# Borders re-ordered and weight halves paced in a two-block transformer kernel

## What was changed

It moves calls at a dozen borders and paces the splits in between. In a projection of 256 tokens wider than 128 columns, the first half of the block two ahead is split ahead of a block and the second half in its middle; VectorE's own skipping of a block at the cross attention's output goes. The first norm is summed by VectorE alone, and TensorE takes both blocks of the first projection chunk by chunk as the norm gives them. The cross attention gets other banks and a side program with the splits and a load of ScalarE's square root table. The embedding and the first filter matrix of the hyena filter are loaded at the crossing into that layer, and its layers stand earlier in the q, k and v projections. The cross products of the second set move from GpSimd to VectorE; the retention's decay tables, score tiles and scaled outputs move to buffers of their own, with the last gate projections drawn between the heads.

```diff
@@ constants @@
-CROSS = (((3, 1), (4, 2)), (5,), (6,))
+CROSS = (((3, 4, 1), (3, 4, 1)), (5, 2), (6,))
...
-APART = ("a", "c", "na")
+APART = ("a", "c", "x", "na")
...
-ZS, TP = (12288, 4096), 0
+ZS = 12288, 4096
+TP = ((18432, 18944), (11776, 26624)), ((0, 512), (1024, 1536))
...
@@ walk: project_t @@
+            behind, x.behind = x.behind, False
+            paced = T == NT and n > P and not (self.putting_off or crossing or apart)
+            if not behind:
+                self.prepare(ahead, paced or last and hurry)
...
+                if behind and m == 1:
+                    self.prepare(ahead, last and hurry)
+                elif paced and not behind and m == n // P // 2 - 1 and not (last and hurry):
+                    self.prepare(ahead - 1)
+                    self.asked -= 1
...
@@ walk: crossed @@
-        self.prepare(AHEAD)
+        if T > NT:
+            self.prepare(AHEAD)
...
+        if T == NT:
+            self.prepare(AHEAD)
+            x.behind = True
...
@@ crossing, cross_steps @@
-                self.some(lat, 3)
+                self.some(lat, 1 if self.name == "dve" else 2)
...
+            if c == 2 and loads is not None:
+                loads()
...
-            if c == 3:
+            if c == 3 and early:
+                self.prepare(AHEAD, True)
+                self.asked -= 1
+            elif c == 3:
...
@@ first_block @@
+        n0["alone"] = True
...
-        self.norm_apply(n0, self.xl, h, self.cl("norm_mix", 0, 8))
+        self.norm_apply(n0, self.xl, h, self.cl("norm_mix", 0, 8), then=lambda c: c in (2, 4) and self.prepare_behind(c // 2 - 1))
...
@@ next_sums, next_norm @@
+    def next_sums(self, N, ahead):
+
+        if self.name == "dve":
+            self.norm_sums(N)
+        self.prepare(ahead)
+        self.asked -= 1
+        if self.name != "dve":
+            self.norm_sums(N)
+
     def next_norm(self, N, x, pair, beside=iter(()), **kw):
-        self.prepare_beside()
         self.some(beside, 6)
-        self.norm_sums(N)
+        self.next_sums(N, 1)
...
@@ layer_one @@
-        self.pipeline(units, values, 5, put_off=False)
-        self.prepare_beside()
+        self.pipeline(units, values, 4, put_off=False, side=self.beside_cross(l))
         nf = self.norm(("ffn", l), NORM1, NT)
-        run(self.project_t(("o_x", l), self.io["w_o_x"][l], 0, 1024, ox, self.add_x(1.0, nf), group=WIDE, wide=1024, hurry="rounded"))
+        run(self.project_t(("o_x", l), self.io["w_o_x"][l], 0, 1024, ox, self.add_x(1.0, nf), group=WIDE, wide=1024, hurry=True, ahead=1))
         h = self.H1(("h ffn", l))
-        self.prepare_beside(True)
-        self.norm_sums(nf)
+        self.next_sums(nf, 0)
...
-        self.norm_apply(nf, self.xl, h, gain=self.cl("norm_ffn", 8 * l, 8), then=lambda c: c == 3 and self.prepare_beside())
+        self.norm_apply(nf, self.xl, h, gain=self.cl("norm_ffn", 8 * l, 8), then=lambda c: c in (1, 4) and self.prepare_beside(c == 1))
...
@@ beside_cross @@
+    def beside_cross(self, l):
+
+        for k in range(8):
+            if k == 4:
+                self.await_memory_values(l)
+            if k in (4, 6):
+                self.prepare(0, k == 4)
+                self.asked -= 1
+            if k == 5:
+                self.load_roots()
+            if k == 7:
+                self.prepare_beside(True)
+            yield
+
...
@@ even (q na, k na, v na) @@
+            if n == 12:
+                self.filter_layer(0)
...
-            if n in (8, 26):
-                self.filter_layer(n // 26)
+            if n == 3:
+                self.filter_sine(0)
+            if n == 6:
+                self.filter_layer(1)
...
+                self.load_window(h)
+            if n == 24:
+                self.filter_sine(1)
+            if n == 26:
...
+            if n == 2:
+                self.filter_sine(2)
             if n == 5:
-                self.filter_sine(1)
-            if n == 9:
...
@@ hyena_latent part @@
-        for _ in range(11):
-            next(out)
+        if self.name == "dve":
+            self.inverse(0, cat2, ctb)
+            self.inverse(1, cat2, ctb)
+            self.some(out, 14)
+            return out
+        self.some(out, 11)
         self.inverse(0, cat2, ctb)
...
@@ odd @@
         for hd in range(4):
+            if hd in (1, 2):
+                self.decay_end(hd + 1)
             if hd < 3:
                 next(units[hd + 1])
             next(units[hd])
-            part = self.ret_part(hd - 1, add) if hd > 0 else iter(())
-            self.some(part, 20 if hd == 3 else 32)
+            part = self.ret_part(hd - 1, add) if hd > 0 else gates
+            self.some(part, (10, 27, 27, 17)[hd])
...
@@ indexer @@
         for k0, nk in k_groups(0, 8):
+            self.index_twice(l, k0)
             self.prepare(AHEAD)
-            self.index_twice(l, k0)
...
@@ tensor engine: project_t @@
-            fresh = x.norm is not None and k0 == 0 and k0 not in x.waited
+            fresh = x.norm is not None and (k0 == 0 or x.norm == "first") and k0 not in x.waited
...
@@ vector engine: products @@
+            if s:
+                e.tensor_tensor(p1, z1, h1, ALU.mult).then_inc(*self.mark())
+                e.tensor_tensor(p2, z0, h1, ALU.mult).then_inc(*self.mark())
+            else:
+                e.wait_ge(*self.after(("cross", n)))
...
```

More of the change, by code:

```diff
@@ L196, in __init__ @@
         self.norms, self.driver, self.crossing, self.order = None, iter(()), False, (0, 1)
+        self.behind = False
     def hi(self, c, a=0, b=None):
@@ L338, in catch_up, with pipeline @@
             f()
-    def pipeline(self, units, filler=None, per=0.0, newest_first=False, side=None, put_off=True, double=False):
-        live, units, owed = [], list(units), 0.0
+    def pipeline(self, units, filler=None, per=0.0, newest_first=False, side=None, put_off=True, double=False, owed=0.0, first=None):
+        live, units = [], list(units)
         self.putting_off = put_off
@@ L365, in pipeline @@
             live = still + new
+            if first is not None:
+                first()
+                first = None
             if not newest_first:
@@ L587, in first_block, with prepare_behind @@
         return h
+    def prepare_behind(self, ahead):
+        self.prepare(ahead)
+        self.asked -= 1
     def prepare_beside(self, part=False):
@@ L610, in layer_one @@
         kv, mp = 21640, self.memory_pair(l)
-        values = self.project_n(("vx", l), self.io["w_kv_x"][l], 256, 256, mp, 2, lambda nb, m, f: self.keep(f, self.A[:, kv + 512 + m * NT:kv + 768 + m * NT], m % 2), group=(0, 7), ahead=1)
+        values = self.project_n(("vx", l), self.io["w_kv_x"][l], 256, 256, mp, 2, lambda nb, m, f: self.keep(f, self.A[:, kv + 512 + m * NT:kv + 768 + m * NT], 0), group=(0, 7), ahead=0)
         qx, hi, lo = 4096, 5120, 5632
@@ L670, in latent_steps @@
         for c in range(8):
+            if c == 0:
+                self.prepare_beside()
             if c == 1:
@@ L874, in even @@
         BI = 20480
-        run(self.project_t("q na", w, 0, 512, h, lambda m, f: self.normed(f, A[:, QA + m * 512:QA + (m + 1) * 512], self.stat("q gain", 1), sqb, rsb)))
-        self.load_window(h)
+        for n, _ in enumerate(self.project_t("q na", w, 0, 512, h, lambda m, f: self.normed(f, A[:, QA + m * 512:QA + (m + 1) * 512], self.stat("q gain", 1), sqb, rsb))):
+            if n == 12:
+                self.filter_layer(0)
         self.load_filter()
@@ L917, in even @@
         beside = chain(hyena(2, VV), hyena(1, X1))
-        self.pipeline(units, beside, 64 / 20)
+        self.pipeline(units, beside, 64 / 20, owed=-0.5, first=lambda: self.await_projected(rsb))
         run(beside)
@@ L938, in even @@
         self.await_outputs(rings[2])
-        for _ in range(11):
-            next(out)
+        if self.name == "dve":
[4 more added lines that the diff above has]
+        self.some(out, 11)
         self.inverse(0, cat2, ctb)
-        for _ in range(5):
-            next(out)
+        self.some(out, 3)
         self.inverse(1, cat2, ctb)
@@ L974, in odd @@
         gb = self.ring("gate r", SG + 4096, 2, 256)
-        for k, _ in enumerate(self.project_t("g r", w, 4096, 2048, h, lambda m, f: self.silu_out(f, A[:, SG + m * NT:SG + (m + 1) * NT], gb), a=0, b=NT)):
+        gates = self.project_t("g r", w, 4096, 2048, h, lambda m, f: self.silu_out(f, A[:, SG + m * NT:SG + (m + 1) * NT], gb), a=0, b=NT)
+        for k in range(112):
+            next(gates)
             if k == 40:
                 self.decay(0)
+                self.decay_end(0)
             if k == 100:
@@ L1057, in norm @@
         A = self.A
-        return {"name": name, "T": T, "bank": STAT, "first": True, "sq": [A[:, off + k * T:off + (k + 1) * T] for k in range(2)],
+        return {"name": name, "T": T, "bank": STAT, "first": True, "alone": False, "sq": [A[:, off + k * T:off + (k + 1) * T] for k in range(2)],
```

(63 more changed lines are left out.)

77 lines of the change are left out of this document (42 added, 35 removed).

## The program it belongs to

```python
for l in range(DEPTH):                      # first block, 256 tokens
    xn = rmsnorm(x, norm_mix[l])
    (qa, ka, va, qb, kb, vb, qc, kc, vc, qi, ki, wi, gates) = split(xn @ w_in[l])
    o_a = chunk_band_attention(qa, ka, va, rel_bias_a[l])
    o_b = diff_attention(rope(qb), rope(kb), vb, lam, lam_init, subln_b[l])
    o_c = dsa_attention(rope(qc), rope(kc), vc, rope(qi), rope(ki), wi, topk)
    g = sigmoid(gates)
    y = g0 * (o_a @ w_up_a[l]) + g1 * (o_b @ w_up_b[l]) + g2 * (o_c @ w_up_c[l])
    x = x + y @ w_out[l]
    x = x + memory_cross_attention(rmsnorm(x, norm_cross[l]), mem_n, w_q_x[l], w_kv_x[l], w_o_x[l])
    x = x + swiglu(rmsnorm(x, norm_ffn[l]), w_gu[l], w_down[l])
x = rmsnorm(x, final_norm)
for i in range(DEPTH):                      # second block, latent and context
    x = x + 0.5 * mod[2] * swiglu_2(modulate(x, mod[0], mod[1]), ffn_a_in[i], ffn_a_out[i])
    h = modulate(x, mod[3], mod[4])
    o = na_hyena_mixer(h, ...) if i == 0 else retention_mixer(h, ...)
    x = x + mod[5] * o
    x = x + 0.5 * mod[8] * swiglu_2(modulate(x, mod[6], mod[7]), ffn_b_in[i], ffn_b_out[i])
return x_lat
```

## The kernel as it stood

| | |
|---|---|
| time, median of 3 runs | 3053.91 us (3043.92 to 3055.2) |
| the profiled execution, its time | 3049.57 us |
| its span in the profile | 3047.5 us |
| TensorE busy | 2945.2 us (97%), 23366 matmuls |
| VectorE busy | 1973.0 us (65%) |
| ScalarE busy | 1272.8 us (42%) |
| GpSimd busy | 229.2 us (8%) |
| granted TensorE clock, mean | 0.984 |
| chain that ended last | TensorE 84%, VectorE 9%, ScalarE 4% |

### Profiler output for the unedited kernel

One profiled execution on the slowest core, in us unless ns is written; L12 is line 12 of the kernel. 1 busy time (PEld: TensorE's weight loads), 2 busy tenths in 40 slices (PEclk: granted clock), 3 DMA queues, 4 the chain that ended last, 5 costly groups with the idle time before them and its releaser, 6 DMA issues.

```text
span 3047.5 us, 55982 instructions
## 1 busy us (share of the span) xinstructions
PE 2945.2 (97%) x23366; PEld 2791.5 (92%) x23366; DVE 1973.0 (65%) x3273; ACT 1272.8 (42%) x2193; POOL 229.2 (8%) x311
## 2 busy tenths in 40 slices
PE   8999899999999999999989999999999998999999
PEld 7889799888989999999967899999999998987899
DVE  5676687567668867766477656665576655435655
ACT  4455554345565562222535252222532234235543
POOL 1311000121100000000011200000000001000000
PEclk9999999999999999999999999999999999999999
DMA  6435366533546735544231124444344443342454
GB/s 203 130 122 178 124 231 235 175 113 115 179 136 229 258 125 193 173 162 163 80 102 42 66 97 153 153 156 135 111 167 166 142 142 111 111 145 84 147 194 137
DMA packets 246241, 448.50 MB, mean 147 GB/s; under 512 B 14739, under 2 KB 88356, under 8 KB 245348
## 3 DMA queue, kind: packets, MB, share of 16 engines
q1 hardware_dynamic: 239072, 430.79, 42.7%
q10 hardware_dynamic: 6916, 14.12, 1.4%
HBM read 442.75 MB, written 1.05 MB: 146 GB/s over the span
## 4 chain that ended last, share of the span: by engine, by line
PE 84%; DVE 9%; ACT 4%; issue 2%; DMA 1%; POOL 1%; ACTq 0%; DVEq 0%; SPq 0%; POOLq 0%
PE ps L1325 66%; DVE split L2125 3%; PE ps L1403 2%; PE ps L1405 2%; PE ps L1404 2%; ACT split L1800 1%; DVE A L2122 1%; PE ps L1280 1%; PE ps L1506 1%; PE ps L1230 1%; PE ps L1530 1%; PE ps L1355 1%; PE ps L1359 1%; PE ps L1356 1%; DVE AR L2125 1%
## 5 line engine op out<-in xcount | busy, mean ns | idle before, releaser
L1325 PE MATMUL ps<-AR,split 128*128 128x256 f32 x18576 | 2228.1, 281 | 20.4 <-DVE split L2125 4.7
L1325 PEld LDWEIGHTS ps<-AR,split 128*128 128x128 f32 x18576 | 2175.3, 189 | 65.4 <-issue 34.3
L2125 DVE TENSOR_TENSOR split<-raw,split 128x1024 fp32r<-128x1024 f32 (+2 forms) x728 | 810.8, 1152 | 584.3 <-ACT split L1800 577.6
L1800 ACT ACTIVATE split<-raw 128x1024 fp32r<-128x1024 f32 (+2 forms) x728 | 687.2, 988 | 789.6 <-PE ps L1325 689.3
L2409 DVE SCALAR_TENSOR_TENSOR junk<-A,cb 128x1024 bf16<-128x1024 f32 x144 | 175.8, 1221 | 36.4 <-DMA A<-w_modT 34.4
L2125 DVE TENSOR_TENSOR AR<-A,AR 128x256 fp32r<-128x256 f32 (+2 forms) x292 | 145.1, 497 | 56.5 <-ACT A L1847 33.4
L2409 DVE SCALAR_TENSOR_TENSOR A<-A,cb 128x1024 f32<-128x1024 f32 x144 | 175.5, 1219 | 0.0
L2669 POOL TENSOR_TENSOR A<-A 128x256 f32<-128x256 f32 x57 | 42.8, 751 | 1618.4 <-ACT A L1816 1614.6
L1869 ACT ACTIVATE AR<-A 128x256 fp32r<-128x256 f32 (+1 forms) x132 | 68.7, 528 | 196.1 <-DVE A L2248 196.1
L2122 DVE SCALAR_TENSOR_TENSOR A<-A,ps 128x256 f32<-128x256 f32 (+1 forms) x196 | 95.4, 506 | 54.1 <-ACT A L1865 48.4
L1865 ACT ACTIVATE A<-ps 128x256 f32<-128x256 f32 (+1 forms) x132 | 63.0, 491 | 130.8 <-PE ps L1325 129.6
(11 more groups left out here) (253 smaller groups left out, 2531.9 us busy)
## 6 DMA issues: line engine op xcount, KB each, us to landing
A<-w_modT SPq DMA_DIRECT2D x144, 512.0 KB, 4.3
raw<-w_in SPq DMA_DIRECT2D x120, 512.0 KB, 4.1
raw<-w_gu SPq DMA_DIRECT2D x80, 512.0 KB, 5.1
raw<-ffn_a_in SPq DMA_DIRECT2D x80, 512.0 KB, 4.4
raw<-ffn_b_in SPq DMA_DIRECT2D x80, 512.0 KB, 4.5
raw<-ret_in SPq DMA_DIRECT2D x48, 512.0 KB, 4.4
raw<-w_down SPq DMA_DIRECT2D x44, 512.0 KB, 4.7
raw<-ffn_a_out SPq DMA_DIRECT2D x44, 512.0 KB, 4.4
```

What stands on the lines that cost most here:

```text
L1325: mm = e.matmul(out[:, s:s + NT], wt[:, c, m_], xs(k0 + c, a + s, a + s + NT), start=first and part + s == 0, stop=last and part == 2 and ...
L1800: e.activation(hi, self.raw_view(q), ACT.Copy).then_inc(*self.mark(("w hi", q)))
L2125: return self.e.tensor_tensor(out, v, hi.bitcast(F32), ALU.subtract)
```

## A guess before measuring

TensorE, busy 2945.2 of 3047.5 us, was taken as the bound. Waits of about 15 us, cross attention 10, clock 5 and the rest 5 sum to 35, of which 31 were kept: 3023 us, range 2996 to 3047.

## On the chip

The edit saved 1.1% of the run time.

The kernel after takes 3016.88 us (median of 4 runs, 3014.53 to 3019.23) where the kernel before, run beside it, takes 3051.16 us. The ratio is 0.989, with a 95% interval of 0.9867 to 0.9913. The profiled executions differ by as much: spans of 3013.2 and 3047.5 us, 34.3 us apart.

What follows compares the result with a forecast made beforehand.

Steps and rivals of the forecast that it cites:

- TensorE bounds the kernel, and dense stretches yield nothing: Whole kernel: only TensorE's 102.3 us of idle are open to a change of order; dense stretches, busy 340 of 340, give nothing.
- The clock term: Window 1530 to 1600, clock 0.90 at 8.4 us idle: denser borders were to give back some 5 us.
- The waits behind a residual add: First matmuls behind a residual add (11.7 us of waits): some 3 us less, as half-splits no longer precede them on VectorE.
- The filter and the products: Hyena layer: the 5.9 us wait for filter weights goes, asked a border earlier; the products' 3.4 us wait loses some 2.
- The waits of the norm sums for a square: Norm sums waiting for a ScalarE square (6.7 us): some 4 us less.
- The first block's cross attention: Last border of each first-block layer (13.4 us idle in the first): re-seating saves a third to a half, 10 us for two.
- The danger from the paced halves: First block's projections: later second-half splits might cost 0.2 us at each of some 200 blocks, giving 3070 us.
- What was put in a lump: All the rest, retention and the start among it: 5 us together.

## Looking back

### Why the prediction was right, and which steps of it missed

**The main cause.** The change took 34 us off the kernel because TensorE stands less at borders (16.0 us of idle less, 13.4 of them in the second block) and because the clock falls less often behind them (18.3 us of busy time less for the same 23366 matmuls, 16.2 of them in the second block). Parts are told here as the lengths of stretches that hold the same matmuls in both traces. The largest are the hyena layer (12.5 us in its two stretches, 15.2 when its part was added alone), the four crossings of the second block (10.5 us; 8.8 when one line was added alone, and 12.1 came back when that line was undone) and the retention (6.6 us, of which 4.2 idle, not tried alone). The forecast said 3023 us, range 2996 to 3047, and it came to 3016.88. The sum held, but in part by luck, because its misses cancel: it took some 30 of its 35 us as waits that end and 5 as clock, where the traces have 16.0 of idle and 18.3 of clock.

**TensorE bounds the kernel, and dense stretches yield nothing.** Right. All but 0.2 us of the difference between the traces is inside twelve stretches around borders. But the idle time of 102.3 us was not all that a change of order could reach, as the prediction had it: 18.3 us came out of the busy time, by the clock.

**The clock term was mis-sized.** The prediction gave 5 us to it, from one window. It is 18.3. In the kernel before the granted clock is halved in or right behind nine of TensorE's ten waits of 2 us or more, and behind some pairs of shorter ones, and the matmuls behind the wait pay for it. With matmuls of ones put into the wait for the filter weights the clock stayed at 1.00 and the same work behind the wait took 10.90 us instead of 13.73. The Trainium skill, TensorE: Matmul & The Clock Gate, under Terms, puts the penalty at about the throttled time times one less the granted share. By that rule the mean clocks of 0.984 and 0.990 give 18.6 us here, an estimate, and the measured 18.3 us of busy time agrees.

**The waits behind a residual add: right line, wrong reason, too small.** The prediction gave 3 us to the first matmuls behind a residual add, and said that half-splits would no longer stand ahead of the add on VectorE. No split stood there. VectorE's timeline of the kernel before, at the crossing into the hyena layer, shows what did:

```profile
1489.75 0.48 DVE L2122 SCALAR_TENSOR_TENSOR X<-ps,mods,X 128x256 f32<-128x256 f32 x1 [1.02 <-PE ps L1280]
...
1492.06 0.43 DVE L2125 TENSOR_TENSOR AR<-A,AR 128x256 fp32r<-128x256 f32 x1 [0.84 <-ACT A L1847]
...
1493.06 0.42 DVE L2125 TENSOR_TENSOR AR<-A,AR 128x256 fp32r<-128x256 f32 x1 [0.24 <-ACT A L1847]
...
1494.04 0.43 DVE L2125 TENSOR_TENSOR AR<-A,AR 128x256 fp32r<-128x256 f32 x1 [0.23 <-ACT A L1847]
1494.38 0.48 DVE L2122 SCALAR_TENSOR_TENSOR X<-ps,mods,X 128x256 f32<-128x256 f32 x1
```

The residual add that frees TensorE's bank (L2122) waits behind three steps of the next norm (L2125 here, each with an addition of L2201 ahead), and each step waits for ScalarE in its turn. With one step there in place of three, the add that follows starts 2.65 us behind the one before it, where it was 4.63:

```profile
1485.04 0.48 DVE L2203 SCALAR_TENSOR_TENSOR X<-ps,mods,X 128x256 f32<-128x256 f32 x1 [0.97 <-PE ps L1344]
...
1487.35 0.43 DVE L2206 TENSOR_TENSOR AR<-A,AR 128x256 fp32r<-128x256 f32 x1 [0.83 <-ACT A L1930]
1487.69 0.48 DVE L2203 SCALAR_TENSOR_TENSOR X<-ps,mods,X 128x256 f32<-128x256 f32 x1
```

TensorE's two waits of 1.8 us became one of 0.9 there, the half clock behind them went, and the four crossings gave 10.5 us. Added alone to the kernel before, the line took 8.8 us off them, nearly all in the first two. The first step of norm still stands ahead of the add, with its 0.83 us for ScalarE.

**The filter and the products.** The prediction took 5.9 us for the wait for the filter weights, gone because they are asked for earlier, and 2 for the wait for the products. The first wait went as said, but the idle of its stretch fell only from 11.5 to 10.5 us. The filter's layers stand earlier now, and its second and third layer wait 2.1 and 1.4 us. The second's wait ends right behind the sine of the first on ScalarE, which had loaded a table ahead of it. ScalarE and then TensorE in the kernel after (start, length, instruction):

```profile
1526.69 1.28 ACT L2097 ACT_TABLE_LOAD   x1
1527.99 0.42 ACT L2097 ACTIVATE A<-A 64x256 f32<-64x256 f32 x1
```
```profile
1528.50 0.93 PE L1696 MATMUL ps<-A 64*64 64x256 f32 x2 [2.14 <-issue]
```

A wait of 1.5 us for a square (L1664), which comes with the shorter crossing ahead, is the third. The stretch is still 5.3 us shorter, and 4.4 of them are busy time: the clock rose from 0.95 to 0.99. So the 5.9 came out near its size, but through the clock and not through the idle. The products' 3.4 us wait went wholly, and its stretch is 7.2 us shorter: it has no idle left and its clock rose from 0.96 to 1.00. Over all traces the two stretches sum to 258.2 to 262.6 us without this part and 247.5 to 250.1 with it.

**The waits of the norm sums for a square.** The sums of a norm on TensorE wait for squares that ScalarE makes. The prediction gave 4 us, and they fell from 6.7 to 2.1. Two of them, of 3.0 us each, stood in the cross attention of the first block. Most of what was won there came back as waits for the low part that GpSimd makes, which rose from 1.6 to 5.3 us.

**The first block's cross attention: wrong sign.** The prediction gave 10 us for its two borders, on the 13.4 us of idle there. They are 3.3 and 3.0 us longer. The first is resolved (95.4 to 96.9 us without the change over four traces, 99.0 to 100.2 with all of it over two); the second is not (80.2 to 83.6, and 83.2 and 83.3). At the end of the mixer ahead of each, the paced halves cost 2.1 us: the second half of a block, split in its middle, now stands ahead of a residual add and of the norm, and with the pacing alone undone the wait for the add fell from 1.5 to 0.4 us and the norm's wait of 1.2 went. But the whole stretches became only 0.7 and 0.5 us shorter by that, as their clock was lower, so how much of the 3.3 is the pacing's stays open. With the cross attention put back as it was, one stretch was 2.4 us shorter and the other 1.1 longer, and their idle hardly moved, so re-seating it was no gain. Idle time at a border was taken for idle time that the edit can reach.

**The danger from the paced halves.** Holding the second half back was to cost 0.2 us at some 200 blocks at worst. (On the forecast of 3023 that is 40 us more, 3063, and not the 3070 that the prediction says.) In the dense stretches it costs nothing, and at the end of the mixer 2.1 us a layer. Without it the kernel took 3013.98 us (3009.26 to 3025.87) where it took 3016.88 with it, a difference that isn't resolved. It brings no part of the gain that could be seen.

**What was put in a lump.** Retention, start and all the rest were given 5 us. Retention gave 6.6 and the start 2.7. The border between the first block's layers gave 4.9 and its end 3.3, for which the sum had no term of their own; they cover 8.2 of the 16.3 us by which the cross attention missed. None of these was tried alone. Retention and the two borders are shorter in every trace of a kernel with the change than in any without; for the start the ranges overlap (68.9 to 72.2 and 71.6 to 75.8 us).

### What to carry to other kernels

Price a wait of TensorE as the wait and the half clock behind it; here the second part was as large as the first. Where TensorE waits for a bank to be freed, read the other engine's timeline for what stands ahead of that one operation: moving two steps of a norm behind a residual add was worth 9 to 12 us, and needed one line. Where work is moved ahead to end a wait, look at what it then waits for itself: the filter's wait of 5.9 us went, and its stretch lost 1.0 us of idle. Compare variants of a long kernel from matmul to matmul, border by border, since the whole time may hide parts of 10 us, and keep the traces of variants that leave a border alone: they show how much that border scatters, up to 3.5 us here.

### What the runs showed that was not expected

Gapless projections at full clock ran at one of two rates in these traces. TensorE is busy 300 of 300 us in each of these, at clock 1.00, in the window 1150 to 1450. The kernel before, and below it the same kernel with the crossing's line alone:

```profile
1150.00:1450.00 300.00, 300.00 (x2549) 300.00 (x2549) 208.15 (x309) 76.64 (x96) 0.00 (x0) 1.00 0.50 167
```
```profile
1150.00:1450.00 300.00, 300.00 (x2649) 300.00 (x2648) 213.08 (x317) 81.56 (x104) 0.78 (x2) 1.00 0.52 173
```

That is 117.8 or 113.3 ns a matmul. In these traces such a rate holds through a whole stretch between two borders and can change at a border; which one a stretch gets differs between kernels that have the same instructions there (the one with the filter's wait filled has 2550 matmuls in this window). The kernels before and after, as profiled, had the same rates in all the stretches between borders, which agree to 0.2 us, so their difference is clean. One dense stretch of 2600 matmuls took 306.2 or 294.7 us. If all of the six long dense stretches, some 11800 matmuls, changed their rate, 4.45 ns each would be 53 us (an estimate). The kernel before was seen from 3033.58 to 3076.32 us beside four of these kernels; that the rate makes this scatter isn't shown, as only the profiled executions have a trace. The Trainium skill, TensorE: Matmul & The Clock Gate, under Back-to-back issue gap, has N / 2.4 + 2.5 ns as the gap of an isolated matmul at full clock, an estimate of 109.2 ns for 256 columns; both measured rates are above it. What sets the rate was not tried and stays open.
